# Another order of the first splits, and a first square root less, in a hybrid decoder layer

**Trace summary.** The page is one execution under the profiler, slowest core; times in us unless marked ns, Lnnn a source line. Parts: engine busy times, 40 slices in busy tenths (PEclk is TensorE's granted clock), DMA queues, the critical chain, the costliest instruction groups (busy, mean ns, idle before and its releaser), DMA issues. The chain is left out here.

```text
span 451.2 us, 5978 instructions
## 1 busy us (share of the span) xinstructions
PE 378.4 (84%) x2256; PEld 193.8 (43%) x2256; DVE 222.2 (49%) x438; ACT 151.7 (34%) x322; POOL 70.8 (16%) x59
## 2 busy tenths in 40 slices
PE   1999996699799899999989999717999999999100
PEld 1554542244344334446544465515655555554000
DVE  2967356969765656347361234571122222222196
ACT  5823122034425436444441135502122222222042
POOL 0000303643350100000000000211233232221100
PEclk9999998889899999999999999956999999999655
DMA  8973321874900474910019996579999999995384
GB/s 292 361 210 98 138 93 52 269 267 140 368 27 0 134 249 143 295 69 2 1 49 397 410 410 271 202 276 388 358 395 410 412 410 409 408 403 229 129 332 170
DMA packets 42321, 109.14 MB, mean 242 GB/s; under 512 B 7864, under 2 KB 8632, under 8 KB 42288
## 3 DMA queue, kind: packets, MB, share of 16 engines
q1 hardware_dynamic: 36000, 94.78, 57.0%
q0 software_dynamic: 5856, 12.81, 7.7%
q10 hardware_dynamic: 432, 1.11, 0.7%
HBM read 100.00 MB, written 16.94 MB: 259 GB/s over the span
## 5 line engine op out<-in xcount | busy, mean ns | idle before, releaser
L1493 PE MATMUL bank<-weights_split,tokens_split 128*128 128x512 f16 (+1 forms) x744 | 175.1, 389 | 2.9 <-DVE x L1223 1.4
L1493 PEld LDWEIGHTS bank<-weights_split,tokens_split 128*128 128x128 f16 (+1 forms) x744 | 70.2, 98 | 94.7 <-issue 18.5
L620 POOL TENSOR_TENSOR big<-big,middle 128x1536 f32<-128x1536 f32 x8 | 28.2, 3531 | 100.4 <-DMA middle<-sample_q 50.9
L1764 PE MATMUL bank<-big,tokens_split 128*64 128x256 f32 x320 | 38.3, 394 | 1.6 <-ACT tokens_split L915 1.6
L1399 DVE TENSOR_TENSOR middle<-bank,middle 128x128 f32<-128x128 f32 x16 | 4.7, 293 | 58.5 <-ACT middle L920 58.5
L1764 PEld LDWEIGHTS bank<-big,tokens_split 128*64 128x64 f32 x320 | 23.6, 142 | 13.3 <-ACT tokens_split L915 2.1
L805 ACT ACTIVATE middle<-bank 128x128 f32<-128x128 f32 (+3 forms) x32 | 13.9, 434 | 38.2 <-PE bank L1541 37.9
L1468 PE MATMUL bank<-ident,big 128*128 128x128 f32 (+1 forms) x92 | 15.0, 299 | 13.8 <-DVE big L999 9.4
L989 DVE SCALAR_TENSOR_TENSOR weights_split<-middle,weights_split 128x1024 f16<-128x1024 f32 x16 | 19.0, 1220 | 13.1 <-ACT weights_split L720 13.1
L654 POOL DMA_INDIRECT tokens_split<-h_rows,middle x16 | 16.2, 1016 | 57.8 <-PE bank L1753 44.9
L636 POOL DMA_DIRECT2D h_rows<-middle x5 | 2.7, 537 | 135.8 <-ACT middle L886 135.8
(11 more groups left out here) (186 smaller groups left out, 506.9 us busy)
## 6 DMA issues: line engine op xcount, KB each, us to landing
big<-in_w_gate SPq DMA_DIRECT2D x10, 1024.0 KB
big<-in_w_up SPq DMA_DIRECT2D x10, 1024.0 KB
big<-in_w_down SPq DMA_DIRECT2D x10, 1024.0 KB
middle<-in_w_in SPq DMA_DIRECT2D x16, 512.0 KB, 6.0
big<-in_cache_win_k SPq DMA_DIRECT2D x24, 256.0 KB, 4.4
middle<-in_cache_win_v SPq DMA_DIRECT2D x24, 256.0 KB, 4.4
big<-in_w_out SPq DMA_DIRECT2D x8, 512.0 KB, 7.0
big<-expert_rows SPq DMA_DIRECT2D x8, 512.0 KB, 6.7
```

Of the source, the lines that this page charges most:

```text
L620: nc.gpsimd.tensor_tensor(prod[:, :, :], kring[:, b % 2], qb[:, b % 2, :].unsqueeze(1).to_broadcast([P, NPAT, W]), ALU.mult).then_inc(prod ...
L1493: ins = T.matmul(out, (hT if rows is None else rows)[:, high_low, k if rows is None else k - 4, tokens], wg[:, place, part, k, columns], s ...
L1764: ins = T.matmul((ptb, ovb)[b][e * CAP:(e + 1) * CAP, 0:2 * FE], xT[:, b, k, e * CAP:(e + 1) * CAP], places[slot][:, 0:2, e, k * FE:(k + 1 ...
```

**Starting point.**

| | before |
|---|---|
| median of three runs | 453.16 us |
| profiled execution, its own time | 453.13 us |
| its span | 451.2 us |
| TensorE busy (matmuls) | 378.4 us, 84% |
| VectorE busy | 222.2 us, 49% |
| ScalarE busy | 151.7 us, 34% |
| mean DMA traffic | 242 GB/s |

**Reference program.**

```python
def rmsnorm(x, g):
    y = x * lax.rsqrt(jnp.mean(x * x, axis=-1, keepdims=True) + EPS)
    return y * g
...
h = rmsnorm(x, ln1_g)                       # (tokens, 1024)
z = jnp.einsum('btd,dc->btc', h, w_in)      # 1024 -> 2560: u, va, q, k, v of 512 each
# q, k: rotary; va: norm and causal spatial gating; attention in three dilations
x = x + mix_out(a_out, b_out, w_out)        # 1024 -> 1024
x = x + hier_moe(rmsnorm(x, ln2_g), ...)    # 32 experts, top 1 group, top 2 experts
y = rmsnorm(x, lnf_g)
```

**Change tried.** Two things are changed, both at the start of the kernel. On ScalarE, one square root of a single column, whose result nobody reads, is gone. It stood ahead of all other activations. Then the order of the copies changes: ScalarE copies both halves of tile 0 before it splits the first weight piece, and both halves of tile 1 before it splits the other three; VectorE makes the low parts of tile 1 after the first weight piece instead of after all four. No arithmetic that reaches an output is changed.

```diff
@@ -729,7 +729,6 @@
                 nc.scalar.activation(v, v, ACT.Sqrt, bias=epsc[0:v.shape[0], :]).then_inc(rooted, 1)
 
             act.wait_ge(eps_set, 1)
-            nc.scalar.activation(stat[:, 71:72], epsc[:, :], ACT.Sqrt)
 
             def square(t):
                 act.wait_ge(x_in[t], 16)
@@ -746,12 +745,12 @@
 
             square(0)
             square(1)
+            turn_h(0)
             split_high(0, 0)
-            turn_h(0)
+            turn_h(1)
             for i in range(1, PIECES):
                 split_high(0, i)
             square(2)
-            turn_h(1)
             square(3)
             turn_h(2)
             square(4)
@@ -1030,9 +1029,10 @@
             norm(0)
             norm(1)
             low_h(0)
-            for i in range(PIECES):
+            split_low(0, 0)
+            low_h(1)
+            for i in range(1, PIECES):
                 split_low(0, i)
-            low_h(1)
             norm(2)
             norm(3)
             dve.wait_ge(rope_in, 32)
```

**Predicted.** Waits among ScalarE, VectorE and TensorE bound the first 21 us, then nearly gapless TensorE. Order +0.5 us, with the extra load (6 in 10) +1.8 us, on 453.3 us: forecast 454.8 us, range 453.4 to 456.1.

**Effect.** Slower: a run takes 0.94% more time than it did.

Six runs of the changed kernel had a median of 458.41 us (457.11 to 458.79), six of the kernel before, the three above among them, 453.47 us (453.13 to 456.08). The ratio, which goes by all runs and not by the two medians, is 1.0094 with a 95% interval of 1.0075 to 1.0113. That is 4.3 us more (3.4 to 5.1), where the medians alone lie 4.9 us apart. The forecast was 454.8 us with a range up to 456.1. Two single runs in what follows, 803.07 us of the kernel before and 684.5 us of the order alone, were slow executions and are left out of every ratio.

What follows compares the result with a forecast made beforehand.

Steps and rivals of the forecast that it cites:

- A load between the first Square and its root: Kernel start, ScalarE: the square-root table is loaded between square(0) and its root, on the path; +1.28 us, 6 in 10.
- The first load comes early and is free: Kernel start, ScalarE: the first Square brings in another table early, while the first tokens are under way; no cost.
- the prediction's term of the loads: Kernel start, ScalarE: one square-root table load on the path ahead of the first root, +1.28 us.
- The new order costs 0.5 us: First projection and tile 2's scaling: low pieces end near 18.9 us, tile 2's transposes start near 20.3 us; about +0.5 us.
- Nothing starts earlier: Kernel start: no gain seen, since tile 1's turned tokens are wanted only by the second projection at 20.8 us.
- The delay is carried one for one to the end: From first projection to kernel end: TensorE is busy nearly without a gap, so its delay reaches the end about one for one.
- the case with a load on the path: Whole kernel: new order plus the extra square-root table load, +1.8 us in sum.
- the case without one: Whole kernel: the new order's cost alone, without the extra table load, +0.5 us.

**Why the prediction had the direction right and the size wrong.**

**The main cause.** The kernel became slower because the removed square root had loaded the square-root table while the first tokens were still under way. Without it ScalarE loads two tables of 1.28 us each on the way to the first scaled tokens, one before the first Square (6.29 us) and one between that Square and its root (8.75 us). TensorE's first transposes moved from 9.35 to 12.08 us. With the root alone taken out and the old order kept, the first transposes were 2.75 us late and the kernel took 456.98 us against 454.77 us, and in a second measurement 456.87 against 454.48 us: 2.1 and 2.5 us more by the ratios of all runs. With the root replaced by a Square, one of the loads went back off the path, the transposes were 1.38 us late, and the cost was 1.3 us (0.5 to 2.1). With the root in place and the order alone changed it was 0.5 us (-0.3 to 1.3).

**A load between the first Square and its root, at 1.28 us.** The prediction gave this 6 chances in 10, from the end of the kernel before, where a Square runs without a load and the load comes with the root behind it. This was right in kind and size. With the root replaced by a Square the root began at 8.70 instead of 7.32 us, 1.38 us late, of which 0.10 us came from x landing later. The Trainium skill, "ScalarE: Activation LUTs", What ACT_TABLE_LOAD costs, gives about 1283 ns for the load and with a drain about 2.66 us for a switch. The trace agrees with the first number (1.28 us) and shows no drain beside it: the load follows the instruction before it and the root follows the end of the load, each within 0.02 us.

**The first load comes early and is free.** This step failed. The prediction let the first Square bring its table in early, beside the flight of the tokens, as the root had done at 1.74 us. In the changed kernel the first load starts at 6.29 us, when x has landed, and the Square starts at 7.58 instead of 6.14 us, of which 0.15 us came from x landing later. So the prediction's term of the loads was 1.28 us and should have been about twice that; it measured 2.73 us at the first transposes. That the load is placed behind the wait is what the trace shows; why it is (two waits stand ahead of this Square, and in the kernel before one load ran ahead of its activation's wait, at 308.78 us) was not tried and stays open.

**The new order costs 0.5 us.** Right in kind and about right in size, with a working that was wrong in part. The times gave 0.5 us (-0.3 to 1.3), which alone would not have told this from nothing. The traces are clearer: with the order alone the second projection started 0.81 us late, and in the whole change it is 3.50 - 2.73 = 0.77 us. The forecast had the last low weight piece near 18.9 us and tile 2's scaling near 20.3 us; with the order alone they ended at 19.03 and 20.43 us. But the first projection was not paced by its last piece, as the prediction had it. It waited for the second one: in the changed kernel the first six matmuls end at 19.33 us and the next start at 19.50 us, when that piece is done behind the low copies of tile 1. With the order alone TensorE loaded its weights without a gap from the third piece on, from 17.94 us. Nor was it the third square, moved behind the last high piece, that put off tile 2's scaling, as the prediction had it: with the order alone its root was done at 18.75 us, and VectorE was at its low pieces until 19.03 us. 0.34 us of the delay are there at the start of the first projection already, because the first weight piece waits for both copies of tile 0 on ScalarE, which the prediction did not name.

**Nothing starts earlier.** Right: in the changed kernel tile 1's turned tokens are ready at 18.05 instead of 18.38 us in spite of the loads, and nobody wants them before the second projection at 24.27 us.

**The delay is carried one for one to the end.** Right in kind, but less exact than it was put. The reason given, that TensorE is busy nearly without a gap, holds only in part: it was busy for 84% of the kernel before, and for 0.95 of the 4 us from 72 to 76 us. In the trace of the changed kernel 3.50 us at the second projection became 3.46 us at the router's first exponential. In the other traces the delay changed on that way: 0.81 to 0.57 us with the order alone, 3.06 to 3.39 and 3.10 to 3.49 us with the root gone, 2.60 to 3.39 us with the Square, 1.09 to 1.59 us with tile 0 alone moved, and 3.76 to 4.27 us in the second trace of the whole change. The five that grew have a granted TensorE clock of 0.86 from 76 to 88 us and 0.72 from 88 to 100 us; the kernel before and the two that did not grow have 0.72 and then 0.86. The two traces of the changed kernel fall on either side, so this is scatter of one and the same kernel. From the router to the loads of the expert rows the first trace of the changed kernel lost another 0.95 us (3.46 to 4.41). Most of that part doesn't follow the change either. From the last copy of an expert's output to those loads the kernel before took 5.82 us and the changed one 6.41 us; with the order alone it took 6.80 us, with tile 0 alone moved 5.74 us, with the Square 6.15 us. The trace of before (453.13 us) is one of the fastest runs of that kernel, so delays against it tend to come out large. Measured again, the whole change cost 3.3 us (2.3 to 4.2).

**The number.** Even the case with a load on the path was put at 1.8 us, and the forecast was drawn towards the case without one, at 0.5 us. The first trace of the changed kernel has 2.7 us of loads and 0.8 us of order at the second projection: 3.5 us. The range ended at 456.1 us, below the 458.41 us measured, because only one of two loads was in it.

**What to carry to other kernels.**

An activation whose result nobody reads may be there for its table. Before one is taken out, look for the function that needs a table soonest after it, and count every load that the first real activations will need, and where each stands against the wait for their data; a load that was hidden for free can turn up on the path, and so can a second one. A copy that is moved ahead of work which TensorE is waiting for can delay it, even when both have to be done anyway; here that was 0.34 us at the start of the first projection. And a delay of under a microsecond is not to be read from one trace of each kernel, as two traces of the same kernel here differed by 0.8 us at the router.

**What the runs showed of the hardware that was not expected.**

**Two loads for two neighbouring activations.** Square runs under the table that the silu of the experts left in place: in the kernel before that table is loaded at 308.78 us, and the Square at 430.06 us has no load ahead of it. It also runs under the square-root table, as the second Square does at 7.89 us behind the first root. Yet in the changed kernel, where the Square is the first activation, a load ahead of it at 6.29 us was followed by another ahead of its root 2.46 us later (8.75 us), so the first table did not serve the root. The Trainium skill, "ScalarE activation tables: per-element evaluation and per-set limits", Table sets in the compiler and the runtime, has the compiler place the loads per block, by the greedy longest run. If the Square and its root count as one block, which no run here shows, one load would have served both by that rule; the trace has two, and the measurement decides.

**The point at which TensorE reaches full speed differs from trace to trace.** The column of the granted clock stands at 1.00 from 9 to 24 us in all these runs, but the weight loads of the first projection tell the level: they start 0.43 us apart at first (512 columns at 1.2 GHz) and about 0.22 us apart later (at 2.4 GHz). Timeline of TensorE's weight loads, kernel before:

```profile
14.73 0.15 PEld L1493 LDWEIGHTS bank<-weights_split,tokens_split 128*128 128x128 f16 x1 [0.28 <-issue]
15.16 4.21 PEld L1493 LDWEIGHTS bank<-weights_split,tokens_split 128*128 128x128 f16 x20 [0.28 <-issue]
```

The same with the root replaced by a Square:

```profile
15.69 0.15 PEld L1493 LDWEIGHTS bank<-weights_split,tokens_split 128*128 128x128 f16 x1 [0.28 <-issue]
16.12 0.15 PEld L1493 LDWEIGHTS bank<-weights_split,tokens_split 128*128 128x128 f16 x1 [0.28 <-issue]
...
19.11 0.15 PEld L1493 LDWEIGHTS bank<-weights_split,tokens_split 128*128 128x128 f16 x1 [0.28 <-issue]
19.48 2.69 PEld L1493 LDWEIGHTS bank<-weights_split,tokens_split 128*128 128x128 f16 x13 [0.22 <-issue]
```

Before, the loads are 0.43 us apart until 15.16 us, so the projection runs at half speed for three matmuls. With the Square in the root's place its pace is 0.43 us until 19.11 us, nine or ten matmuls, though VectorE had finished the last weight piece by 18.57 us. The transposes ahead of it were the same 16 at the same pace. That is where the 7.35 us for the first projection come from, 1.41 us more than before, about half of the delay of 2.60 us in that trace. With the root gone and the old order it was 6.44 and 6.56 us in two runs, with tile 0 alone moved 6.76 us. In the whole change the first six matmuls ran at half speed too, but the wait for the second weight piece until 19.50 us covered nearly all of it.

Whether the later start of the work moved this point is not shown. The same changed kernel, traced twice, was at full speed behind that wait in one trace (first projection 17.00 to 23.56 us) and still had one step at the slow pace behind it in the other, where a load of weights at 19.97 us came 0.28 us after the end of the one before (17.03 to 23.82 us). And with tile 0 alone moved the transposes were only 0.11 us late, but the first projection took 0.82 us more. What the traces do show is that this point alone was worth up to 1.4 us between two of them, as much as a table load.
